# A three-layer block stack: the second layer's side work in pieces between its projection tiles, and another order of tiles in layer one

### What does this kernel compute?

```python
def _rwkv7_mixer(h, w_in, mu, w0, w2, a0, a2, g2, k_k, k_a, r_k, lnx_w, lnx_b):
    proj = h @ w_in                                    # 1024 -> 2592 + 256
    z, q_mem = proj[..., :RW_SHIFT], proj[..., RW_SHIFT:]
    z_prev = jnp.pad(z, ((0, 0), (1, 0), (0, 0)))[:, :-1]
    z = z + (z_prev - z) * mu
    r, k, v, zw, za, zg = _split(z, [MIX_WIDTH] * 3 + [DECAY_LORA, ICLR_LORA, GATE_LORA])
    w_log = -jax.nn.softplus(-(w0 + jnp.tanh(zw) @ w2)) - 0.5
    decay = jnp.exp(-jnp.exp(w_log.astype(jnp.float32)))
    a = jax.nn.sigmoid(a0 + za @ a2)
    g = jax.nn.sigmoid(zg) @ g2
    kk = (k * k_k).astype(jnp.float32).reshape(B, S, H, N)
    kk = kk / jnp.maximum(jnp.sqrt(jnp.sum(kk * kk, axis=-1, keepdims=True)), 1e-12)
    k = k * (1 + (a - 1) * k_a)
    ...
    y = _wkv7_scan(rh, wh, kh, vh, -kk, kk * ah)

def _mem_attention(q_mem, mem_n, w_kv):
    k, v = jnp.split(mem_n @ w_kv, 2, axis=-1)
    ...
    s = jnp.einsum('bshd,bmhd->bhsm', q, k).astype(jnp.float32) * (HEAD_DIM ** -0.5)
    p = jax.nn.softmax(s, axis=-1).astype(v.dtype)
    return jnp.einsum('bhsm,bmhd->bshd', p, v).reshape(B, S, MEM_WIDTH)
```

### What does the change do?

Layer two: the order of projection tiles becomes low-rank inputs, memory query, then keys, receptances and values in threes of panels. After each tile `rw_pieces(i)` runs a piece of the side work on each engine: the low-rank products of one pair from tile 4 on, one step of the memory attention from tile 5 on, and the steps of the preparation at the tiles of `RP0`. Three products per pair go from VectorE to GpSimd, the low-rank weights are loaded by ScalarE's queue into the arena instead of the ring, and the memory attention uses banks 4 to 7 with single buffers. Layer one: the six query tiles come ahead of the compression tiles.

```diff
-            gemm(cmp_jobs, n1a, n1a, 1)
+            gemm(nsa_q, n1a, n1a, 1)
+            gemm(cmp_jobs)
...
-            gemm(nsa_jobs, then={5: lambda: gemm([gate_job]), 7: cmp_scores, 12: lambda: cmp_turned(cmp_turns[0]),
+            gemm([gate_job])
+            gemm(nsa_rest, then={1: cmp_scores, 6: lambda: cmp_turned(cmp_turns[0]),
...
+        LORA0, ATT0 = 4, 5
+        RP0 = (7, 10, 13, 15, 19, 20)
...
-            gemm(shift_jobs, n1b, n1b)
-            gemm(qm1_jobs)
-            read_out(pe, jobs_of(qm1_jobs))
-            read_out(pe, jobs_of(shift_jobs[-4:]))
-            attention("mem1")
-            arrived(lora_panels[0])
-            arrived(lora_panels[1])
-            pe.wait_ge(lora_in, 2)
-            for j in range(JP + 2):
...
+            def rw_pieces(i):
+                if 0 <= i - LORA0 < JP:
+                    lora(i - LORA0)
+                k = i - ATT0
+                if 0 <= k < 8:
+                    mem_scores(mem1[k])
+                if 0 <= k - 2 < 8:
+                    mem_turn(mem1[k - 2])
+                if 0 <= k - 3 < 8:
+                    mem_values(mem1[k - 3])
+                for j in range(JP):
+                    if RP0[j] + 1 == i:
+                        rp_norm(j)
+                for j in range(JP):
+                    if RP0[j] + 3 == i:
+                        rp_bonus(j)
+
+            gemm(rw_jobs, n1b, n1b, then={i: lambda i=i: rw_pieces(i) for i in range(len(rw_jobs))})
+            rw_pieces(len(rw_jobs))
...
+            pe.wait_ge(rp_mul, 3 * JP)
```

VectorE's keys of a pair (at tile `RP0[j] + 2`, behind that tile's evacuation), and GpSimd's three products:

```diff
+            def rp_keys(j):
+                t2_, t3_, t4_, t5_, t6_ = tmp[j]
+                t1_ = bT[:, j, :]
+                dve.wait_ge(rp_root, j + 1)
+                dve.wait_ge(mixed, shift_n[j] + 1)
+                link(V.scalar_tensor_tensor(kkT[:, j, :], kT7[:, j, :], col("rw_k_k", j), t2_, ALU.mult, ALU.mult))
+                link(V.tensor_scalar(t2_, t1_, -1.0, col("rw_k_a", j), ALU.add, ALU.mult))
+                V.tensor_tensor(t1_, kkT[:, j, :], t1_, ALU.mult)
+                link(V.scalar_tensor_tensor(kT7[:, j, :], t2_, 1.0, kT7[:, j, :], ALU.add, ALU.mult))
+                V.scalar_tensor_tensor(t4_, rT[:, j, :], col("rw_r_k", j), kT7[:, j, :], ALU.mult, ALU.mult).then_inc(rp_rk, 1)
...
+            for j in range(JP):
+                t2_, t3_, t4_, t5_, t6_ = tmp[j]
+                pool.wait_ge(rp_rk, j + 1)
+                pool.wait_ge(rp_exp, j + 1)
+                for x, f in ((bT, t6_), (kT7, t6_), (rT, t5_)):
+                    nc.gpsimd.tensor_tensor(x[:, j, :], x[:, j, :], f, ALU.mult).then_inc(rp_mul, 1)
```

More of the change, by code:

```diff
@@ L253, in block_stack @@
         rp_exp = sem("rp_exp")
-        rp_max = sem("rp_max")
+        rp_mul = sem("rp_mul")
+        lora_w = sem("lora_w")
+        mem_out = sem("mem_out")
         rp_scan = sem("rp_scan")
@@ L448, in block_stack @@
         nsa_jobs, cmp_jobs = [], []
+        slopes = alibi_slopes(H1)
+        pair = lambda h: (h // 6) * 3 + h % 3
+        for gp in range(2):
+            for r in range(3):
+                w = split_panel(KC, P, *[
+                    ((lambda s, gg=gg: s[:, 0:KC * P].rearrange("p (k g d) -> p k g d", k=KC, g=2)[:, :, gg, :]),
+                     wn[:, (3 * (2 * gp + gg) + r) * HD:(3 * (2 * gp + gg) + r + 1) * HD].rearrange("(k p) d -> p k d", p=P))
+                    for gg in range(2)])
+                t, mm, v = feature_tile(w, 0, P, hT, "v")
+                nsa_jobs.append((t, mm, [x[:, gp * 3 + r, :] for x in qT], v, qscale[:, gp * 3 + r:gp * 3 + r + 1]))
         cmp_src = [blk(20, 4), blk(48, 4)]
@@ L484, in block_stack @@
         cmp_res = [tile("v") for _ in range(2)]
[L485 to L495, removed]
+        nsa_q, nsa_rest = nsa_jobs, []
         w = columns(wn, MIX + 6 * KV, 36)
@@ L502, in block_stack @@
                 t, mm, v = feature_tile(w, c * P, P, hT, "v")
-                nsa_jobs.append((t, mm, dst[:, c, :] if whole else [x[:, c, :] for x in dst], v, HD ** -0.5 if whole else 1.0))
+                nsa_rest.append((t, mm, dst[:, c, :] if whole else [x[:, c, :] for x in dst], v, HD ** -0.5 if whole else 1.0))
         for c0, v_ in ((MIX + 3 * KV, vs), (MIX + 5 * KV, vw)):
@@ L507, in block_stack @@
                 t, mm, v = token_tile(w, 0, KV, hT, range(2 * i, 2 * i + 2), "va"[i % 2])
-                nsa_jobs.append((t, mm, v_[:, 2 * i:2 * i + 2, :], v, range(2 * i, 2 * i + 2)))
+                nsa_rest.append((t, mm, v_[:, 2 * i:2 * i + 2, :], v, range(2 * i, 2 * i + 2)))
+        nsa_jobs = nsa_q + nsa_rest
         cmp_bank = lambda i, e: bank[4 + 2 * e + i // 2][:, i % 2 * 6 * NCMP:i % 2 * 6 * NCMP + 6 * NCMP]
@@ L638, in block_stack, with rw_panel, shift_job, rw_tiles @@
         ffn[0].append(n1b)
-        tzr = blk(18, 2)
+        tzr = ntmp
         wr = a["rw_w_in"][0]
[L641 to L648, removed]
+        rw_jobs = []
+        def rw_panel(b):
+            return columns(wr, b * M, M)
+        def shift_job(w, c, j, m=P):
+            dst = blk(j)[:, 0, :] if j < 18 else (lo, lo2, lo3)[j - 18][0:m, :]
+            t, mm, v = feature_tile(w, c * P, m, hT, "v", m=m)
+            rw_jobs.append((t, mm, dst, v, j, m))
+        LORA0, ATT0 = 4, 5
+        RP0 = (7, 10, 13, 15, 19, 20)
+        rp_tiles = [{} for _ in range(JP)]
+        def rw_tiles(i):
+            if 0 <= i - LORA0 < JP:
+                rp_tiles[i - LORA0].update(w=tile("a"), a=tile("a"), g=tile("a"))
+            for j in range(JP):
+                if RP0[j] + 1 == i:
+                    rp_tiles[j]["n"] = tile("v")
+            for j in range(JP):
+                if RP0[j] + 3 == i:
+                    rp_tiles[j]["b"] = tile("v")
+        w = rw_panel(9)
+        for c in range(2):
+            shift_job(w, c, 18 + c)
         w = columns(wr, 2560, 32)
-        t, mm, v = feature_tile(w, 0, 32, hT, "v", m=32)
-        shift_jobs.append((t, mm, lo3[0:32, :], v, 20, 32))
+        shift_job(w, 0, 20, 32)
         w = columns(wr, 2592, M)
@@ L654, in block_stack @@
             t, mm, v = feature_tile(w, c * P, P, hT, "v")
[L655 to L660, removed]
+            rw_jobs.append((t, mm, qm1[:, c, :], v, None, HD ** -0.5))
@@ new lines, in block_stack @@
+        rw_tiles(LORA0)
+        for b3 in range(3):
+            for b in (3 + b3, b3, 6 + b3):
+                w = rw_panel(b)
+                for c in range(2):
+                    shift_job(w, c, 2 * b + c)
+                    rw_tiles(len(rw_jobs) - 1)
+        rw_tiles(len(rw_jobs))
+        shift_n = {j: n for n, j in enumerate(x[4] for x in rw_jobs if x[4] is not None)}
+        lw = blk(14, 3)[:, :, :].rearrange("p a w -> p (a w)")
+        lw2 = blk(10, 2)[0:32, :, :].rearrange("p a w -> p (a w)")[:, 0:MIX]
@@ L661, in block_stack @@
+        lora_dmas = [(lw[0:64, 0:MIX], a["rw_w2"][0]), (lw[64:128, 0:MIX], a["rw_a2"][0]),
+                     (lw[:, MIX:2 * MIX], a["rw_g2"][0, 0:P, :]), (lw2, a["rw_g2"][0, P:160, :])]
         att_stage["mem1"] = [len(groups)]
-        mem_groups(1, qm1, (18, 20, 22, 30), (24, 26, 28))
+        mem_groups(1, qm1, (18, 20, 22, 30), (24, 26, 28), [bank[7], bank[7]])
         att_stage["mem1"].append(len(groups))
-        gT = blk(48, 6)
-        rp_tiles = [{} for _ in range(JP)]
-        for j in range(JP + 2):
[L668 to L673, removed]
@@ L674, in block_stack @@
-        for p in lora_panels:
-            until_tile(p, rp_tiles[-1]["g"])
+        mem1 = groups[att_stage["mem1"][0]:]
+        for i, g in enumerate(mem1):
+            g["s"] = [bank[4][:, 0:M], bank[5][:, 0:M]]
+            g["P"] = [blk((4, 5, 21)[i % 3])[:, 0, w * M:w * M + M] for w in range(2)]
+            g["PTs"] = blk(22 + i % 2)[:, 0, :]
+            g["PT"] = [g["PTs"][:, w * M:w * M + M] for w in range(2)]
+        gT = blk(48, 6)
         second = [t_[:, 0:6, :].rearrange("p k s -> p (k s)").bitcast(F32) for t_ in (h_hi, h_lo)]
-        tmp = [[blk(41 + i)[:, 0, :] for i in range(6)] + [rsb[:, :]],
-               [second[i // 3][:, i % 3 * S:i % 3 * S + S] for i in range(6)] + [blk(47)[:, 0, :]]]
+        tmp = [[blk(i)[:, 0, :] for i in ((41, 42, 43, 44, 45) if j % 2 == 0 else (36, 37, 38, *((16, 17) if j == 1 else (46, 47))))]
+               for j in range(JP)]
@@ new lines, in lora @@
+            def lora(j):
+                if j == 0:
+                    pe.wait_ge(lora_in, 2)
+                    pe.wait_ge(lora_w, 16 * len(lora_dmas))
+                t, s_ = rp_tiles[j], slice(j * P, j * P + P)
+                b_ = lambda n: bank[t[n].bank][:]
+                products(t["w"], [(b_("w"), [(lw[0:64, s_], lo[0:64, :], None)])])
+                products(t["a"], [(b_("a"), [(lw[64:128, s_], lo[64:128, :], None)])])
+                products(t["g"], [(b_("g"), [(lw[:, MIX + j * P:MIX + j * P + P], lo2, None),
+                                             (lw2[:, j * P:j * P + P], lo3[0:32, :], None)])])
@@ new lines, in mem_scores, with mem_turn @@
```

(251 more changed lines are left out.)

57 lines of the change are left out of this document (15 added, 42 removed).

### What does the profiler show before the change?

How to read it: one execution, slowest core, us unless ns; L and a number is a source line. 1 busy time by engine, 2 the same in 40 slices (tenths; PEclk the granted TensorE clock), 3 DMA queues, 4 the chain that set the end, 5 groups by cost and what they waited for, 6 DMA issues and landing times.

```text
span 2331.0 us, 36132 instructions
## 1 busy us (share of the span) xinstructions
PE 2143.9 (92%) x15535; PEld 1161.5 (50%) x15673; DVE 1131.7 (49%) x1684; ACT 825.5 (35%) x1338; POOL 271.7 (12%) x340
## 2 busy tenths in 40 slices
PE   6798889999999998799889999998998888999998
PEld 3646554444444443688734444454465435444444
DVE  4755763454433447644454544343546454555221
ACT  3333763233222347321243332343325434323122
POOL 2500331000001000122110000011002212000000
PEclk9898999999999997899989999998999999999999
DMA  4452002433223210300013332432230021232320
GB/s 130 118 139 73 2 2 66 116 94 105 92 89 109 79 47 1 92 4 4 3 37 109 96 103 73 136 118 73 73 127 1 19 64 61 92 109 91 108 91 37
DMA packets 203843, 173.61 MB, mean 74 GB/s; under 512 B 20416, under 2 KB 179332, under 8 KB 203684
## 3 DMA queue, kind: packets, MB, share of 16 engines
q1 hardware_dynamic: 203130, 171.22, 24.3%
q10 hardware_dynamic: 554, 0.07, 0.0%
HBM read 169.18 MB, written 2.10 MB: 73 GB/s over the span
## 4 chain that ended last, share of the span: by engine, by line
PE 80%; DVE 8%; ACT 6%; issue 3%; POOL 2%; SPq 0%; DMA 0%; POOLq 0%; DVEq 0%; ACTq 0%
PE banks L1075 47%; PE banks L1118 16%; PE banks L1321 5%; POOL arena L929 2%; PE banks L1156 2%; ACT w_hi L1561 1%; DVE w_lo L2036 1%; PE banks L1176 1%; PE banks L1333 1%; ACT arena L1666 1%; PE banks L1133 1%; PE banks L1490 1%; DVE banks L2132 1%; ACT arena L1676 1%; PE banks L1089 1%
## 5 line engine op out<-in xcount | busy, mean ns | idle before, releaser
L1075 PE MATMUL banks<-arena,w_hi 128*128 128x512 bf16 (+3 forms) x2053 | 601.1, 374 | 5.5 <-DVE arena L2056 3.3
L2036 DVE TENSOR_TENSOR w_lo<-wring,w_hi 128x2048 bf16<-128x2048 f32 (+3 forms) x162 | 356.0, 2198 | 460.0 <-ACT w_hi L1561 456.4
L1561 ACT ACTIVATE w_hi<-wring 128x2048 f16<-128x2048 f32 (+3 forms) x162 | 294.6, 1821 | 464.2 <-PE banks L1118 266.2
L1075 PE MATMUL banks<-arena,w_lo 128*128 128x512 f16 (+1 forms) x1056 | 394.7, 374 | 3.3 <-issue 0.2
L1118 PE MATMUL banks<-arena,w_hi 128*128 128x512 f16 (+1 forms) x1179 | 355.0, 380 | 10.8 <-DVE xT L2111 4.4
L1075 PEld LDWEIGHTS banks<-arena,w_hi 128*128 128x128 f16 x2112 | 206.7, 98 | 245.9 <-DVE arena L2056 5.9
L1075 PE MATMUL banks<-h_hi,w_hi 128*128 128x512 f16 (+1 forms) x680 | 261.3, 384 | 16.9 <-DVE h_lo L2056 12.2
L1075 PE MATMUL banks<-h_hi,w_lo 128*128 128x512 f16 (+1 forms) x680 | 260.6, 383 | 2.5 <-issue 0.4
L929 POOL TENSOR_TENSOR arena<-arena,ntmp 128x512 f32<-128x512 f32 (+1 forms) x80 | 102.6, 1282 | 1280.6 <-ACT ntmp L1591 1274.9
L1075 PE MATMUL banks<-h_lo,w_hi 128*128 128x512 bf16 (+1 forms) x638 | 244.7, 384 | 0.0
L1118 PE MATMUL banks<-arena,w_lo 128*128 128x512 f16 x608 | 231.0, 380 | 2.0
(11 more groups left out here) (382 smaller groups left out, 2627.7 us busy)
## 6 DMA issues: line engine op xcount, KB each, us to landing
wring<-in_w_ffn_in SPq DMA_DIRECT2D x88, 512.0 KB, 5.0
wring<-in_w_ff SPq DMA_DIRECT2D x32, 1024.0 KB, 5.1
wring<-in_w_ffn_out SPq DMA_DIRECT2D x20, 1024.0 KB, 5.1
wring<-in_rw_w_in SPq DMA_DIRECT2D x11, 1024.0 KB, 5.2
wring<-in_w_in SPq DMA_DIRECT2D x11, 1024.0 KB, 5.1
wring<-in_nsa_w_in SPq DMA_DIRECT2D x7, 1024.0 KB, 5.3
wring<-in_w_mem_kv SPq DMA_DIRECT2D x4, 1024.0 KB, 5.3
wring<-in_w_o SPq DMA_DIRECT2D x4, 1024.0 KB, 6.4
```

Source lines behind the costliest of these rows:

```text
L1075: last = mm(v, p[0], p[1], start=(i == 0), stop=(i == len(prods) - 1))
L1561: A(w_hi[:, at[0] % NSPLIT, 0:w["size"]], wring[:, w["slot"], 0:w["size"]], ACT.Copy).then_inc(split_hi, 1)
L2036: V.tensor_tensor(w_lo[:, sl, 0:w["size"]], wring[:, w["slot"], 0:w["size"]], w_hi[:, sl, 0:w["size"]], ALU.subtract).then_inc(split_lo, 1)
```

### How long did it take before?

| | before |
|---|---|
| time, median of 3 runs | 2329.78 us (2326.72 to 2330.3) |
| the profiled execution: time, span | 2332.74 us, 2331.0 us |
| TensorE (PE) products busy | 2143.9 us, 92% |
| VectorE (DVE) busy | 1131.7 us, 49% |
| ScalarE (ACT) busy | 825.5 us, 35% |
| GpSimd (POOL) busy | 271.7 us, 12% |
| chain that ended last: PE, DVE, ACT | 80%, 8%, 6% |
| GpSimd, sum of two 128x512 float32 tiles (and smaller), mean | 1282 ns |
| clock granted to TensorE, mean of the run | 0.963 |

### What was predicted before the run?

TensorE was taken to bound the kernel almost everywhere (92% of the span busy). From 2329.8 us, 22 us for layer two's side work between projection tiles and 6 us for layer one came off: 2302 us, range 2285 to 2318.

### What happened to the run time?

Faster: a run takes 0.52% less time than it did.

| | before | changed |
|---|---|---|
| time, median (lowest to highest) | 2330.3 us (2326.72 to 2331.83), 5 runs | 2319.31 us (2314.05 to 2319.94), 5 runs |
| ratio to before, 95% interval | | 0.9948 (0.9935 to 0.996) |
| span of the profiled execution | 2331.0 us | 2313.0 us |
| first row sums of layer two's norm, start | 749.61 us | 739.39 us |
| from there to the recurrence | 200.56 us | 196.16 us |

The kernel is faster by 11 us, 0.5%. The profiled execution of the changed kernel, 2314.76 us, is one of the two short ones of its five (the others took 2319.3 to 2319.9), and that of the kernel before, 2332.74 us, lies above its median, so the spans show 18 us: 10.2 us are gained before layer two's row sums, 4.4 us in the stretch from them to the recurrence, where most of the change acts, and 3.4 us after it, where nothing was changed.

What follows compares the result with a forecast made beforehand.

Steps and rivals of the forecast that it cites:

- forecast gain of 22 us: Layer two, last projection product to recurrence: 85 us become about 51, less 9 us and 3 us that come back.
- the sum: Whole kernel: 2329.8 us less 22 us in layer two and 6 us in layer one, giving 2302 us.
- the end of the last pair: After layer two's last tile: two VectorE operations, five for the keys, three GpSimd products; 9 us in all.
- Layer one: query tiles first, gain 6 us: Layer one: six query tiles moved to the front; memory copy about 26 us later, later work 33 us earlier relative to it.
- TensorE's own work of the side steps: Layer two: 16.6 us for memory attention and about 35 us for recurrence preparation at full clock, about 51 us.
- In-order waits: Within layer two's side-work pieces, above all ScalarE's gate chain ahead of the first low-rank product: 3 us.
- The busy sums: Layer two's projection tiles with side work added: VectorE some 110 us, ScalarE some 107 us, so neither becomes the bound.
- slower case: Layer two: each piece waits on TensorE for the engine before, 3 to 5 us at 23 tiles; 2340 us, chance slower 0.04.
- the gains of 34 and 6 us: The 34 us in layer two and layer one's 6 us, which the slower case said waits would eat.
- GpSimd's products at 1.28 us: End of layer two's last pair: three GpSimd products of about 1.28 us each, counted within the 9 us.

### Why was the prediction wrong?

The forecast was 2302 us, 28 us less than before; the kernel took 2319.31 us, 11 us less, above the range.

The main cause of the measured outcome: ScalarE's split of the next weight panel (the 16-bit high half, which VectorE needs to make the low half) stood in its list behind the key factors of a pair, which wait for VectorE, so a wait of the side work became a wait of the main work. With nothing but the split put ahead of the factors, the kernel took 2297.25 us against the changed kernel's 2319.31 (2297.37 against 2314.76 in the two profiled executions), and the stretch from layer two's row sums to the recurrence 180.4 us instead of 196.2. The forecast gain of 22 us there meant 178.6 us; the order of two things in one engine's list accounts for 15.7 of the 17.6 us that were missing.

In the terms of the sum, two were too small: TensorE's waits between the tiles, put at 3 us, came to 14.3, and the end of the last pair, put at 9 us, to 18.4. Against that, TensorE's busy time ahead of that end was some 4 us shorter than forecast (162.7 us against 115 for the projections and 51 for the side work). The earlier split shortened the first part by 10.5 us and the end by 5.3.

Point by point:

- *Layer one: query tiles first, gain 6 us.* Right. With that part alone the kernel took 2325.66 us against 2331.49, 5.8 us less; the memory copy, which had to come 26 us later by the forecast, came 25.7 us later there and 23.9 in the changed kernel.
- *TensorE's own work of the side steps, 51 us when spread between the tiles.* Right within 3 us: TensorE was busy for 113.2 us with the projections alone in the kernel before and for 166.8 us in the whole stretch now, 53.6 more. This is the one thing that the spreading gained: its products ran at a mean clock of 0.94 instead of 0.91, and busy time fell by 9.9 us. The 128x512 float32 products that sum a pair's norms and bonus took 0.69 us on average between the tiles, and 0.92 in the kernel before.
- *In-order waits, 3 us.* This step failed. The busy sums (110 us of VectorE and 107 us of ScalarE) were near, 120 and 102 were measured in 196 us, and neither engine was full; but it does not follow that neither holds TensorE up. ScalarE's gate chain ahead of the first low-rank product, which the prediction named, cost 2.3 us, and other waits ahead of the last projection product's end 12 us more, 10.7 of them for the pairs' norm and bonus products. These follow a loop: TensorE's norm product, VectorE's bound, ScalarE's factors and behind them the split, VectorE's half of the split, its evacuation of the next tile and the keys, TensorE's bonus product. Four waits of VectorE for the split, from 800 us on, were 3.4 to 5.6 us each, near the 3 to 5 us per tile that the prediction had set down for its slower case, but at four tiles and not at 23. That case was also summed too low: 3 to 5 us at 23 tiles are 69 to 115 us, and 69 less the gains of 34 and 6 us would make 2359 us, not 2340.
- *The end of the last pair, 9 us.* Too small by half: 18.4 us passed between the last projection product and the recurrence. The sum had the operations of the last pair only. The pair before it was still in VectorE's list, so the keys and the closing steps of both pairs, two token-shift mixes and two low halves of the memory attention's output ran there one after another: VectorE was busy for 18.1 of the 18.4 us. With the last two pairs' steps one tile earlier these 18.4 us became 12.0, and the kernel took 2312.54 us; with the split first they became 13.1, so part of the backlog came from the loop.
- *GpSimd's products at 1.28 us, beside VectorE.* Their cost to VectorE was left out, and beside VectorE three of them took 4.6 to 5.1 us, not 3.8. VectorE was busy for 120.2 us of the stretch with the products on GpSimd and for 120.5 us with them on VectorE: the move took next to nothing off it. Three VectorE operations that overlap GpSimd's products took 4.50 us, and 1.97 us in the kernel with the products on VectorE, which took 2308.76 us. The Trainium skill, "SBUF — State Buffer", section "SBUF: two separate sides", says that VectorE and GpSimd share a pair of ports as "an exclusive lock, not a bandwidth split", which concerns VectorE operations with two SBUF inputs or in a 2-port mode. The trace agrees: the scan of two SBUF tiles rose from 1.22 to 2.28 us, while an evacuation from PSUM, with one SBUF input, kept its 0.68 us beside such a batch. Not every operation with two SBUF inputs was slowed: one at 932.45 us, as one product ended and the next began, kept 0.68 us. These delays mattered as part of the loop: with the split ahead, the stretch was 180.4 us with the products on GpSimd and 180.0 us with them on VectorE.
- *Not in the sum.* With the new order a panel of 32 columns, not 256, is split just ahead of layer one's last residual additions: VectorE's half takes 0.42 us instead of 2.29, and from the start of that split to layer two's row sums 10.1 us pass instead of 12.6. This gained 2.5 us. No run has that panel alone, but with layer one's order alone, which leaves that panel at 256 columns, the 12.6 us stayed. The 3.4 us from the recurrence to the end in the one profiled execution are not explained; the kernels with the change, whose instructions are the same there, took from 1375.6 to 1379.9 us for that part, a spread as large as the gain.

So the waits did not vanish (23.5 us of TensorE's before, 28.5 now): a chain at the end of a stage was turned into a loop between tiles. The Trainium skill, "Perfetto Trace Analysis", section "Optimization Strategy", says that interleaving regimes whose most-contended engines differ may improve performance. Here the interleaving paid nearly in full only once the shared lists were ordered for it: 20.1 us were gained in the stretch with the split first, 4.4 us without.

### What carries over to other kernels?

When side work is put between the tiles of a main loop, write down for each engine what stands in its in-order list just behind every wait of the side work; if that is something the main loop needs (a weight split, an evacuation), the wait passes on to the main loop, however much idle time the busy shares show. Put what has no outside dependence ahead of what waits. Price the end of the pipeline as everything still in the list of the engine that finishes last, not as the last item's own steps.

### What did the runs show of the hardware?

Elementwise products on GpSimd cost VectorE about the time that VectorE would have taken for them itself: a batch of three took 4.6 to 5.1 us on GpSimd and 1.89 us on VectorE, and it lengthened the VectorE operations beside it by 2.0 to 2.5 us. A VectorE copy of eight values per partition, 0.16 us otherwise, took 1.23 us beside such a batch. GpSimd was slowed too: six products in a row, while VectorE stood idle for about half of them, took 7.85 us, 1.3 us each, against 1.5 to 1.7 us each in the batches of three.

The clock granted to TensorE fell where it waited: 0.61 over the 18 us before the recurrence, in which it was busy for 4.15 us, against 1.00 over the projections of the kernel before. A pair of 128x512 float32 products took 2.07 us after the wait of 6.4 us, and 1.13 us after one of 1.5 us. A wait of TensorE so cost more than its length: of the 15.7 us that the earlier split gained, 3.6 were busy time of TensorE, over the same 718 products, at a mean clock of 0.97 instead of 0.94.
